# A heads: the next pair's scores behind the values one back, two pieces between a slot's transposes, a pair's first exponentials at the slot's top

## What was changed

Four edits in `make_schedule()`. Behind the values of the pair one back it puts `a_weights` of that slot's second chunk and the scores of the next pair, which stood in the next slot. Where a slot's scores have so been put already, its first exponentials go to its top, ahead of the first transposes. Two pieces instead of one then stand between the two sets of transposes. The number of pieces in a slot stays. This holds for pairs 2 to 7.

```diff
@@ make_schedule()
-        if last[0] == "a":
+        if last[0] == "a" and ("a_weights", 2 * last[1] + 1) not in steps:
             steps.append(("a_weights", 2 * last[1] + 1))
...
+        elif kind == "a" and ("a_scores", now) in steps:
+            steps.append(("a_exp", 2 * now))
         elif kind == "a":
             first.append(("a_scores", now))
...
             if which == "a":
-                take(1)
-                count -= 1
-                if kind == "a":
+                scored = ("a_exp", 2 * now) in steps if kind == "a" else False
+                take(1 + scored)
+                count -= 1 + scored
+                if kind == "a" and not scored:
                     steps.append(("a_exp", 2 * now))
                 steps.append(("a_transpose", 2 * unit + 1))
...
             steps.append((f"{which}_values", unit))
+            if which == "a" and kind == "a" and now + 1 < STEPS_A:
+                steps += [("a_weights", 2 * now + 1), ("a_scores", now + 1)]
```

## What the kernel has to compute

```python
def hybrid_layer(x, ...):                    # x: (1, 1024, 1024) float32
    h = rmsnorm(x, pre_g)
    p = h @ w_in
    aq, ak, av, ag, bq, bk, bv, bg = split_projection(p)
    # A: 8 heads of 64 on 2 KV heads, chunks of 64 queries on 128 keys,
    #    ALiBi, one sink per head in the softmax
    ya = sliding_window_sink_attention(aq, ak, av, sinks) * silu(ag)
    # B: 4 heads, two softmax maps each, chunk-causal over all keys, ALiBi
    yb = differential_attention(bq, bk, bv, lam, lambda_init, subln_g) * silu(bg)
    y = concatenate([ya, yb], -1) @ w_out
    return x + rmsnorm(y, post_g)
```

## Baseline

| | |
|---|---|
| median of 3 runs | 516.6 us (514.8 to 516.66) |
| the profiled execution | 516.59 us, span 514.8 us |
| PE busy | 502.6 us (98%) |
| PEld busy | 422.4 us (82%) |
| DVE busy | 290.1 us (56%) |
| ACT busy | 250.7 us (49%) |
| POOL busy | 103.9 us (20%) |
| chain that ended last | PE 87%, DVE 4%, ACT 3%, issue 3%, DMA 2%, POOL 1% |
| granted clock of PE | 0.998 of full speed |

### One profiled run, no edit

How to read it: one execution, slowest core, us unless ns; L and a number is a source line. 1 busy time by engine, 2 the same in 40 slices (tenths; PEclk the granted TensorE clock), 3 DMA queues, 4 the chain that set the end, 5 groups by cost and what they waited for, 6 DMA issues and landing times.

```text
span 514.8 us, 7436 instructions
## 1 busy us (share of the span) xinstructions
PE 502.6 (98%) x2724; PEld 422.4 (82%) x2724; DVE 290.1 (56%) x692; ACT 250.7 (49%) x566; POOL 103.9 (20%) x131
## 2 busy tenths in 40 slices
PE   8999999999999999999999999999999999999995
PEld 8999987888877888888887777788788888888884
DVE  4959733556566555546457677554764493433332
ACT  7932644555565457555567766633543471221211
POOL 1060504222022020212043334222303000000000
PEclk9999999999999999999999999999999999999999
DMA  8810042030110110110102020111000734332221
GB/s 309 270 46 0 2 121 81 5 78 0 42 43 16 27 41 1 42 41 6 37 10 56 19 43 0 43 42 41 1 0 1 183 145 144 121 104 83 81 93 71
DMA packets 41540, 32.05 MB, mean 62 GB/s; under 512 B 18784, under 2 KB 36128, under 8 KB 41504
## 3 DMA queue, kind: packets, MB, share of 16 engines
q1 hardware_dynamic: 38912, 26.85, 18.6%
q10 hardware_dynamic: 2592, 4.72, 2.5%
HBM read 26.88 MB, written 4.19 MB: 60 GB/s over the span
## 4 chain that ended last, share of the span: by engine, by line
PE 87%; DVE 4%; ACT 3%; issue 3%; DMA 2%; POOL 1%; SPq 0%; DVEq 0%; POOLq 0%; ACTq 0%
PE proj L1220 39%; PE scores L1326 15%; PE scores L1151 9%; PE scores L1241 6%; PE banks L1262 6%; PE banks L1252 3%; PE scores L1287 2%; DVE k_stack L992 2%; PE proj L1151 1%; PE banks L1151 1%; PE banks L1295 1%; PE banks L1307 1%; DMA w_raw<-in_w_in 1%; DVE a_weights L1087 1%; PE banks L1271 1%
## 5 line engine op out<-in xcount | busy, mean ns | idle before, releaser
L652 POOL TENSOR_TENSOR w_lo<-w_raw,w_hi 128x256 fp32r<-128x256 f32 x84 | 63.4, 785 | 183.4 <-ACT w_hi L730 183.4
L1220 PE MATMUL proj<-hT_hi,w_hi 128*128 128x512 f32 x336 | 90.0, 400 | 1.2 <-DVE k_stack L992 0.6
L1220 PE MATMUL proj<-hT_hi,w_lo 128*128 128x512 f32 x336 | 89.4, 400 | 0.0
L1220 PE MATMUL proj<-hT_lo,w_hi 128*128 128x512 f32 x336 | 88.5, 399 | 0.0
L1220 PEld LDWEIGHTS proj<-hT_hi,w_hi 128*128 128x128 f32 x336 | 60.5, 188 | 14.5 <-DVE k_stack L992 1.0
L1220 PEld LDWEIGHTS proj<-hT_hi,w_lo 128*128 128x128 f32 x336 | 60.6, 188 | 13.3 <-issue 1.9
L1047 DVE CUSTOM_DVE_ANT_0 weights<-scores,dist_b 128x128 f32<-128x128 f32 (+7 forms) x64 | 45.9, 754 | 43.7 <-PE scores L1241 43.4
L1220 PEld LDWEIGHTS proj<-hT_lo,w_hi 128*128 128x128 f32 x336 | 60.6, 188 | 11.9 <-issue 0.8
L805 ACT ACTIVATE weights<-weights,small 128x128 f32<-128x128 f32 (+7 forms) x64 | 49.0, 768 | 14.9 <-DVE small L1047 14.8
L815 ACT ACTIVATE weightsT<-banks 128x512 f32<-128x512 f32 (+3 forms) x48 | 23.6, 492 | 58.8 <-PE banks L1252 58.7
L656 POOL TENSOR_TENSOR small<-small 128x4 f32<-128x4 f32 (+2 forms) x17 | 14.1, 828 | 161.7 <-DVE small L1129 108.3
(11 more groups left out here) (125 smaller groups left out, 742.5 us busy)
## 6 DMA issues: line engine op xcount, KB each, us to landing
w_raw<-in_w_in SPq DMA_DIRECT2D x13, 512.0 KB, 4.0
w_raw<-in_w_in SPq DMA_DIRECT2D x16, 256.0 KB, 3.5
x_res<-in_x SPq DMA_DIRECT2D x8, 512.0 KB, 4.6
out<-y_out ACTq DMA_DIRECT2D x16, 256.0 KB, 2.3
x_all<-in_xT SPq DMA_DIRECT2D x7, 512.0 KB, 7.5
wo_raw<-in_w_out SPq DMA_DIRECT2D x8, 256.0 KB, 5.6
wo_raw<-in_w_out SPq DMA_DIRECT2D x4, 512.0 KB, 9.6
wv_raw<-in_w_in SPq DMA_DIRECT2D x8, 160.0 KB, 7.1
```

Source lines behind the costliest of these rows:

```text
L652: nc.gpsimd.tensor_tensor(w_lo[:, n % SPLIT, k], w_raw[:, n % RAW, k], w_hi[:, n % SPLIT, k].bitcast(F32), ALU.subtract).then_inc(w_lo_rea ...
L1220: last = nc.tensor.matmul(to, w[:, slot, k, :], h[:, k, HALF * half:HALF * half + HALF], start=(p == 0 and k == first), stop=(p == PIECES ...
```

## Forecast, written ahead of the run

TensorE was taken to bound the eight slots of the A heads. New stalls of 6.5 us, less 1 us of old waits and perhaps 0.5 us of smaller ones, gave 521.4 us, slower, 80% range 517.0 to 524.5.

## Timing with the edit

The kernel now needs 1.1% more time.

| | before | after |
|---|---|---|
| median | 515.7 us (514.52 to 516.66, 4 runs) | 521.21 us (520.12 to 522.47, 4 runs) |
| ratio | | 1.0108, 95% interval 1.0084 to 1.0131 |
| span of the profiled execution | 514.8 us | 519.0 us |
| PE busy | 502.6 us (98%) | 501.0 us (97%) |
| ACT busy | 250.7 us (49%) | 250.3 us (48%) |

The kernel is 1.1% slower, about 5.5 us. No engine does more work; the difference is idle time of TensorE, and a stretch at a lower clock. The executions of the kernel before fall into two groups, near 514.5 and near 516.3 us, so its median moves with the share of each: it was 516.6 us of three executions when the forecast was made, and is 515.7 us of four here.

What follows compares the result with a forecast made beforehand.

Steps and rivals of the forecast that it cites:

- the forecast one: Slots of pairs 2 to 7: ACT's copy of the first transposes stands behind the first exponentials, about 1.7 us; second transposes wait.
- The sum by slot: TensorE's waits before the second transposes: pair 2 1.5 us, 3 1.6, 4 2.7, 6 0.7, 5 and 7 none.
- 6.5 us of waits: Slots of pairs 2 to 7: TensorE's stalls for ACT's copy before the second transposes, 6.5 us in all.
- 1.5 us of gain: A heads' slots: 1 us of old waits (ACT's copy, GpSimd's weights) goes, and perhaps 0.5 us of smaller ones.
- The strongest way to the other side: A heads' slots: earlier scores keep ACT ahead, two pieces hide the rest; only old waits go, 515.5 us; within 0.5%: 0.14.

## Review

### Why the prediction was right

**The cause was the forecast one.** The change put a pair's first four exponentials, about 1.7 us, ahead of ACT's copy out of the one bank through which all transposes go, and TensorE stalled at the second transposes for that copy: 6.4 us in four slots, where it had waited 0.5 us for such a copy in all of the stage. With the whole change but the copy put back ahead of the exponentials the kernel took 513.14 us against 521.21 with the whole change, and the waits fell to 1.0 us. With only the exponentials put ahead of the copy in the kernel before, it took 528.56 us against 515.7. That is both directions of the same switch.

**The sum by slot held.** The prediction, 521.4 us with a range of 517.0 to 524.5, followed ACT's queue from the slot's scores and set it against the time at which TensorE wants the copy:

| pair | ahead of the copy on ACT | predicted us | measured us |
|---|---|---|---|
| 2 | output copy, Q store, conversion, exponentials | 1.5 | 1.52 |
| 3 | K store, exponentials | 1.6 | 1.68 |
| 4 | K store, conversion, exponentials | 2.7 | 2.63 |
| 6 | short store, exponentials, one piece less of cover | 0.7 | 0.60 |
| 5, 7 | short store, or the exponentials alone | 0 | 0 |

It held since ACT takes its instructions in the order of the list and each one's duration stood in the trace. The Trainium skill, "PSUM — Partial Sum Buffer", section "Engine vs sequencer instructions", calls ScalarE's queue strict FIFO; the traces agree: in pair 4's slot store, conversion, exponentials and copy end and begin back to back in list order, though the transposes that the copy reads were done by 297.4 us and it began at 301.14.

**Two terms were off, and the start too.** The sum had 6.5 us of waits less 1.5 us of gain, so 5 us. Missing was the clock: behind the 2.63 us wait TensorE was granted 1.2 of 2.4 GHz, and four transposes and two pieces took 4.00 us instead of 2.41, 1.6 us more. With that slot's weight conversion moved behind the copy and nothing else, the wait was 1.69 us, the slowing was gone and the kernel took 517.98 us. Too small was the gain, 1.5 us forecast and 2.1 measured. The waits view showed 0.9 us to be won, but in the timeline of the kernel before more was lost than it names:

```profile
296.33 1.18 PE L1220 MATMUL proj<-hT_hi,w_hi 128*128 128x512 f32 x4
297.60 0.63 PE L1295 MATMUL banks<-ident,a_weights 128*128 128x128 f32 x4
```

From a piece behind the scores to the transposes there are 1.27 us here and 1.03 in other slots (286.85 to 287.88), and no wait is named on the row. The prediction also had no term for what stands behind a slot's first transposes: the scores started 0.53 to 0.58 us behind them, the piece that took their place starts 0.36 us behind them, and that is about 1.2 us over six slots.

With 6.4 and 1.6 less 2.1, the stretch from pair 1's scores to the output projection, the same work in both kernels, is 5.9 us longer, where the sum had 5. The two errors so cancel only in part. What closes the gap to 0.2 us (521.21 us against 521.4) is the start: the forecast added 4.8 us to a median of 516.6 us, and the measured difference is 5.5 us on one of 515.7, with one more execution of the same kernel. The mechanism and the waits were right; so close a hit is luck.

**The strongest way to the other side did not happen, but half of it is true.** It had it that ACT stays ahead because its scores come sooner and the two pieces hide the rest. Scores did come sooner and the two pieces do hide time: with three pieces each wait was 0.9 us shorter and the kernel took 516.73 us. Only two are not enough: in pair 4's slot TensorE wants the bank about 5.4 us behind the start of the scores, and the store (2.45 us), the conversion (1.05), the exponentials (1.7) and the copy (0.60) ended 8.1 us behind it.

**What is not settled.** No run had the early scores without the two pieces between the transposes, or the reverse. The traces put about 1.2 us of the gain down to the scores (0.53 to 0.58 us from transposes to scores before, 0.36 from transposes to a piece now, in six slots). Which part of the change did away with the other late places, 1.55 us, is not shown. Each kernel has one trace, so a difference of a tenth of a us in these sums means nothing.

### What to carry to other kernels

When one bank passes through several engines, write down for each reader what stands ahead of it in its own queue, in microseconds, and compare that with the filler work that the bank's next writer has. Work that is needed late (exponentials of the next pair, a weight conversion) belongs behind the short copy that frees the bank. Splitting a change into its parts pays: here the exponentials' new place lost 8 us, and with it left out the others gained 0.4% (0.996, interval 0.9945 to 0.9974).

### What the runs showed of the hardware

- TensorE's clock fell to 1.2 of 2.4 GHz behind waits that were short. In the changed kernel it fell behind the 2.63 us wait, and not behind 1.52 or 1.68 us. With the exponentials alone moved it fell behind a 1.99 us wait (the second of six), and neither behind one of 1.97 nor behind one of 2.14 us. So the length of a single wait does not settle it, and the expectation that it does was too simple. The Trainium skill, "TensorE: Matmul & The Clock Gate", section "What's actually happening", says that the gate goes by how busy the array has been recently; the runs do not contradict that, and they do not show what exactly counts.
- Each of the two falls cost about 1.6 us (in the changed kernel 4.00 against 2.41 us for the same work) and shows in no view of waits, only in the granted clock and in longer matmuls. The windows of the kernel with the exponentials alone moved, behind its 1.99 us wait and behind its 2.14 us wait:

```profile
292.00:294.00 2.00, 2.00 (x7) 1.57 (x6) 1.91 (x4) 1.95 (x9) 0.00 (x0) 0.66 0.00 0
294.00:296.00 2.00, 2.00 (x10) 0.77 (x8) 0.60 (x3) 0.28 (x3) 1.04 (x1) 0.50 0.00 0
...
304.00:306.00 2.00, 1.74 (x10) 1.55 (x11) 1.93 (x5) 1.13 (x5) 0.72 (x2) 1.00 0.04 9
```
